# Gate units and latent products of an attention layer in one stage

**Trace summary.** One profiled execution on the slowest core, in us unless ns is written; L12 is line 12 of the kernel. 1 busy time (PEld: TensorE's weight loads), 2 busy tenths in 40 slices (PEclk: granted clock), 3 DMA queues, 4 the chain that ended last, 5 costly groups with the idle time before them and its releaser, 6 DMA issues. The chain is left out here.

```text
span 3050.1 us, 37218 instructions
## 1 busy us (share of the span) xinstructions
PE 2644.0 (87%) x13026; PEld 2118.9 (69%) x13026; DVE 1467.0 (48%) x2662; ACT 1177.7 (39%) x1674; POOL 429.7 (14%) x388
## 2 busy tenths in 40 slices
PE   4999699989639999999549999788897988899996
PEld 3887666659638888888437887477897765555586
DVE  3542721122329999999550330666422035555522
ACT  5222411111107777877341351232413134344431
POOL 0000000000022222222100351132210000112220
PEclk8999899999659999999769999899998988999998
DMA  3110112102129999999452691656621221000121
GB/s 94 35 49 21 32 46 54 35 28 84 65 72 403 381 379 380 378 383 388 191 160 82 169 279 42 166 128 159 148 91 35 79 55 28 8 15 16 39 94 63
DMA packets 270046, 408.21 MB, mean 134 GB/s; under 512 B 93051, under 2 KB 186875, under 8 KB 269788
## 3 DMA queue, kind: packets, MB, share of 16 engines
q1 hardware_dynamic: 237200, 334.50, 33.2%
q0 software_dynamic: 21296, 54.63, 5.7%
q10 hardware_dynamic: 11420, 17.32, 1.9%
HBM read 354.88 MB, written 66.49 MB: 138 GB/s over the span
## 5 line engine op out<-in xcount | busy, mean ns | idle before, releaser
L3132 ACT ACTIVATE lattn_pT<-ps 128x512 f32<-128x512 f32 (+1 forms) x160 | 91.9, 575 | 185.1 <-PE ps L3075 184.1
L157 DVE TENSOR_TENSOR moe_wd_low<-moe_wd_raw,moe_wd_high 128x1024 fp32r<-128x1024 f32 x128 | 150.6, 1216 | 8.4 <-ACT moe_wd_high L1386 8.4
L3089 PE MATMUL ps<-lattn_pT,c_v 128*65 128x512 f32 (+3 forms) x384 | 149.7, 485 | 0.0
L157 DVE TENSOR_TENSOR moe_wg_low<-moe_wg_raw,moe_wg_high 128x1024 fp32r<-128x1024 f32 x128 | 148.0, 1217 | 2.5 <-ACT moe_wg_high L1386 2.3
L157 DVE TENSOR_TENSOR moe_wu_low<-moe_wu_raw,moe_wu_high 128x1024 fp32r<-128x1024 f32 x128 | 147.8, 1214 | 0.1
L150 PE MATMUL ps<-ab_h,abp_w 128*128 128x512 f32 x336 | 134.9, 401 | 3.5 <-DVE abp_w L157 3.5
L151 PE MATMUL ps<-ab_h,abp_w 128*128 128x512 f32 x336 | 134.2, 399 | 0.0
L152 PE MATMUL ps<-ab_h,abp_w 128*128 128x512 f32 x336 | 134.0, 399 | 0.0
L1386 ACT ACTIVATE moe_wd_high<-moe_wd_raw 128x1024 fp32r<-128x1024 f32 x128 | 128.1, 1052 | 0.0
L318 PE MATMUL ps<-ident,n_h 128*128 128x128 f32 x256 | 36.7, 317 | 103.7 <-DVE n_h L292 60.8
L2327 PE MATMUL ps<-att_qx,att_kx 65*128 65x256 f32 (+1 forms) x512 | 112.5, 352 | 15.1 <-DVE att_sT L2522 15.1
(11 more groups left out here) (527 smaller groups left out, 7649.0 us busy)
## 6 DMA issues: line engine op xcount, KB each, us to landing
moe_wg_raw<-in_w_e_gate_dram SPq DMA_DIRECT2D x128, 512.0 KB
moe_wu_raw<-in_w_e_up_dram SPq DMA_DIRECT2D x128, 512.0 KB
moe_wd_raw<-in_w_e_down_dram SPq DMA_DIRECT2D x128, 512.0 KB
qk_parts<-abp_high POOLq DMA_DIRECT2D x58, 256.0 KB, 12.1
qk_parts<-abp_full POOLq DMA_DIRECT2D x58, 256.0 KB, 12.0
abp_raw<-in_ab_w_in_dram SPq DMA_DIRECT2D x22, 512.0 KB, 5.3
proj_w_raw<-in_w_in_dram SPq DMA_DIRECT2D x20, 512.0 KB
merge_raw<-in_w_in_dram SPq DMA_DIRECT2D x16, 512.0 KB
```

Source lines behind the costliest of these rows:

```text
L157: return dve.tensor_tensor(low, x, high.bitcast(F32), ALU.subtract)
L3089: mm = pe.matmul(ps[0:C_V + 1, acc + half, q0 + skip - half * HALF:HALF], v, pT[:, g % SUMS, off + skip:off + n], start=(b == 0), stop=(j ...
L3132: act.activation(pT[:, g % SUMS, 0:total], ps[:, 4 + g % 2, 0:total], ACT.Exp, scale=C_SCALE).then_inc(e_done, 1)
```

**Starting point.**

| what | before |
|---|---|
| median of 3 runs | 3058.4 us (3054.71 to 3066.36) |
| profiled execution | 3051.82 us |
| its span in the trace | 3050.1 us |
| TensorE busy in the span | 2644.0 us (87%) |
| VectorE busy | 1467.0 us (48%) |
| ScalarE busy | 1177.7 us (39%) |
| mean granted TensorE clock | 0.932 |

**Task.**

```python
def mla_layer(h, positions, w_in, q_norm, w_qb, kv_norm, w_kvb, w_out):
    splits = list(np.cumsum([C_Q_RANK, C_KV_RANK, C_ROPE]))     # 256, 128, 32
    c_q, c_kv, k_pe, z = jnp.split(h @ w_in, splits, axis=-1)   # z: 1024 columns, the gate
    q = (rmsnorm_2(c_q, q_norm) @ w_qb).reshape(b, s, C_HEADS, C_NOPE + C_ROPE)
    kv = (rmsnorm_2(c_kv, kv_norm) @ w_kvb).reshape(b, s, C_HEADS, C_NOPE + C_V)
    ...
    k_pe = rope(k_pe[:, :, None], cos, sin)[:, :, 0]
    ...
    return (o * jax.nn.silu(z)) @ w_out
```

**Change tried.** One function `gate_latents` replaces `gate` and `latents`. TensorE runs gate units 0 to 11, then the eight tiles of latent products, then gate units 12 to 15, then the transposes. The latents' weights are loaded and split between the first gate units; ScalarE and VectorE do norms, tables and rotation in program order before the last four units' activations. The gate's weight buffers are placed over tiles (`wkv`, `cqT`, `ckvT`, `kT`) that are written later, so `wkv` is loaded after unit 13. The store of X stands after the first three gate loads.

```diff
...
-def gate(nc, K, h, oT, w_in, col, tag, x_dram):
...
-def latents(nc, K, C, h, w_in, q_norm, kv_norm, positions, inv_freq):
+def gate_latents(nc, K, C, h, oT, w_in, q_norm, kv_norm, positions, inv_freq, x_dram):
...
-        n_loads = 5
+        raw_loaded, w_high, w_split = [sc.sem("raw0"), sc.sem("raw1")], sc.sem("lat_high"), sc.sem("lat_split")
+        n_loads = 4
+        wkv_loaded = sc.sem("wkv_loaded")
+        x_stored, done, out_sem = sc.sem("x_stored"), sc.sem("done"), sc.sem("out")
+        stride = (C["cqT_at"] - C["wkv_at"]) // 4
+        apart = nc.alloc_sbuf_tensor_at("gate_w", [P, 2, stride], F32R, offset=C["wkv_at"])
+        gw = apart[:, :, 0:2 * KT * P].rearrange("p s (a k c) -> p s a k c", a=2, k=KT)
+        graw = nc.alloc_sbuf_tensor_at("gate_raw", [P, 3, KT, P], F32, offset=C["ckvT_at"])
+        W = {"raw": graw, "w": gw, "slots": 2, "loaded": [sc.sem(f"w{i}") for i in range(3)], "high": sc.sem("w_high"), "split": sc.sem("w_split"),
+             "used": done, "used_at": [2 * n + 2 for n in range(KT)], "steps": [16 * (n // 3 + 1) for n in range(KT)]}
+        UNITS, EARLY = 2 * KT, 12
         with nc.Block() as block:
             @block.sync
             def _(sp):
-                for k in range(KT):
+                def load_gate(j):
+                    if j >= 3:
+                        sp.wait_ge(W["split"], j - 2)
+                    sp.dma_start(graw[:, j % 3, :, :], tiled_rows(w_in[:, C_LAT + j * P:C_LAT + (j + 1) * P])).then_inc(W["loaded"][j % 3], 16)
+
+                def load_latent(k):
                     if k >= 2:
                         sp.wait_ge(w_split, k - 1)
                     sp.dma_start(raw[:, k % 2, :], w_in[k * P:(k + 1) * P, 0:C_LAT]).then_inc(raw_loaded[k % 2], 16)
+
+                for j in range(3):
+                    load_gate(j)
+                for t in range(NT):
+                    sp.dma_start(x_dram[t * P:(t + 1) * P, :], K["X"][:, t, :]).then_inc(x_stored, 16)
+                load_gate(3)
+                load_latent(0)
+                load_latent(1)
                 sp.dma_start(pos_i[:, :], positions.rearrange("(t p) -> p t", p=P)).then_inc(loaded, 16)
                 sp.dma_start(fr[:, :], inv_freq.partition_broadcast(P)).then_inc(loaded, 16)
                 sp.dma_start(gq[:, :], q_norm.rearrange("(k p) -> p k", p=P)).then_inc(loaded, 16)
                 sp.dma_start(gkv[:, :], kv_norm.rearrange("(k p) -> p k", p=P)).then_inc(loaded, 16)
-                sp.dma_start(C["wkv"][:, :], C["w_kvb"]).then_inc(loaded, 16)
+                load_gate(4)
+                load_gate(5)
+                load_latent(2)
+                load_latent(3)
+                load_gate(6)
+                load_latent(4)
+                load_latent(5)
+                load_gate(7)
+                load_latent(6)
+                load_latent(7)
+                sp.wait_ge(done, 2 * 6 + 2)
+                sp.dma_start(C["wkv"][:, :], C["w_kvb"]).then_inc(wkv_loaded, 16)
+                sp.wait_ge(wkv_loaded, 16)
+                sp.wait_ge(x_stored, 16 * NT)
 
             @block.tensor
             def _(pe):
+                def gate(u):
+                    j, half = u // 2, u % 2
+                    pe.wait_ge(W["split"], j + 1)
+                    cols = slice(half * HALF, (half + 1) * HALF)
+                    for k in range(KT):
+                        mm = multiply_split(pe, ps[:, u % 8, :], (gw[:, j % 2, 0, k, :], gw[:, j % 2, 1, k, :]), (h[:, 0, k, cols], h[:, 1, k, cols]),
+                                            k == 0, k == KT - 1)
+                    mm.then_inc(done, 1)
+
+                for u in range(EARLY):
+                    if u >= 8:
+                        pe.wait_ge(out_sem, u - 7)
+                    gate(u)
+                pe.wait_ge(w_split, KT)
                 for t in range(NT):
+                    pe.wait_ge(out_sem, 8 + t + 1 if t < EARLY - 8 else EARLY)
                     cols = slice(t * P, (t + 1) * P)
                     for k in range(KT):
-                        if t == 0:
-                            pe.wait_ge(w_split, k + 1)
                         mm = multiply_split(pe, ps[:, t, 0:C_LAT], (h[:, 0, k, cols], h[:, 1, k, cols]), (w[:, 0, k, :], w[:, 1, k, :]), k == 0, k == KT - 1)
                     mm.then_inc(made, 1)
+                for u in range(EARLY, UNITS):
+                    pe.wait_ge(copied, u % 8 + 1)
+                    gate(u)
                 pe.wait_ge(copied, NT)
                 pe.wait_ge(roped, 1)
                 for t in range(NT):
                     pe.wait_ge(scaled, 2 * t + 2)
+                    if t >= 4:
+                        pe.wait_ge(out_sem, EARLY + t - 4 + 1)
                     for j in range(3):
                         pe.transpose(ps[:, t, j * P:(j + 1) * P], ck[:, t, j * P:(j + 1) * P], ident[:, :])
                     pe.transpose(ps[0:C_QK, t, 3 * P:4 * P], kp[:, t, :], ident[:, :]).then_inc(turned, 1)
 
             @block.scalar
             def _(act):
-                for k in range(KT):
-                    act.wait_ge(raw_loaded[k % 2], 16 * (k // 2 + 1))
-                    act.activation(w[:, 0, k, :], raw[:, k % 2, :], ACT.Copy).then_inc(w_high, 1)
+                def gate(u):
+                    act.wait_ge(done, u + 1)
+                    if u % 2 == 1 and u // 2 + 2 < KT:
+                        high_weights(act, W, u // 2 + 2)
+                    act.activation(oT[:, u // 2, (u % 2) * HALF:(u % 2 + 1) * HALF], ps[:, u % 8, :], ACT.Silu).then_inc(out_sem, 1)
+
+                high_weights(act, W, 0)
+                high_weights(act, W, 1)
+                for u in range(EARLY):
+                    gate(u)
+                    if 1 <= u <= KT:
+                        k = u - 1
+                        act.wait_ge(raw_loaded[k % 2], 16 * (k // 2 + 1))
+                        act.activation(w[:, 0, k, :], raw[:, k % 2, :], ACT.Copy).then_inc(w_high, 1)
+                act.wait_ge(x_stored, 16 * NT)
                 act.wait_ge(ang_ready, 1)
                 act.activation(sn[:, :, :], red[:, :, :], ACT.Sin).then_inc(tables, 1)
                 act.activation(cs[:, :, :], mag[:, :, :], ACT.Sin).then_inc(tables, 1)
...
                 act.activation(std[:, :, :], var[:, :, :], ACT.Sqrt).then_inc(std_ready, 1)
+                for u in range(EARLY, UNITS):
+                    gate(u)
                 for t in range(NT):
                     act.wait_ge(turned, t + 1)
                     for j in range(2):
...
                 link.n = 1
-                for k in range(KT):
-                    dve.wait_ge(w_high, k + 1)
-                    low_part(dve, w[:, 1, k, :], raw[:, k % 2, :], w[:, 0, k, :]).then_inc(w_split, 1)
+                low_weights(dve, W, 0)
+                low_weights(dve, W, 1)
+                for u in range(EARLY):
+                    if u % 2 == 1 and u // 2 + 2 < KT:
+                        low_weights(dve, W, u // 2 + 2)
+                    if 1 <= u <= KT:
+                        k = u - 1
+                        dve.wait_ge(w_high, k + 1)
+                        low_part(dve, w[:, 1, k, :], raw[:, k % 2, :], w[:, 0, k, :]).then_inc(w_split, 1)
                 dve.wait_ge(loaded, 16 * n_loads)
...
                     norm_transpose(nc, K, A["norm_w_2"][1], "n4", halves=h)
-                    gate(nc, K, h, oT, w_c, C_LAT, "cz", x4_dram)
-                    latents(nc, K, C, h, w_c, A["c_q_norm_2"][0], A["c_kv_norm_2"][0], A["positions_2"][0], inv_freq)
+                    gate_latents(nc, K, C, h, oT, w_c, A["c_q_norm_2"][0], A["c_kv_norm_2"][0], A["positions_2"][0], inv_freq, x4_dram)
```

More of the change, by code:

```diff
@@ L2614, in latents @@
         sc = Scope(nc, ctx, "lat")
-        raw = sc.sb("raw", [P, 2, C_LAT])
-        w = sc.sb("w", [P, 2, KT, C_LAT], F32R)
+        raw = sc.sb("lat_raw", [P, 2, C_LAT])
+        w = sc.sb("lat_w", [P, 2, KT, C_LAT], F32R)
         ck = K["X"][:, :, 0:C_LAT]
@@ L2628, in latents @@
         cs, sn = C["cos"], C["sin"]
-        raw_loaded, w_high, w_split = [sc.sem("raw0"), sc.sem("raw1")], sc.sem("w_high"), sc.sem("w_split")
-        n_loads = 5
+        raw_loaded, w_high, w_split = [sc.sem("raw0"), sc.sem("raw1")], sc.sem("lat_high"), sc.sem("lat_split")
[9 more added lines that the diff above has]
+        UNITS, EARLY = 2 * KT, 12
         with nc.Block() as block:
```

**After the run.** The kernel now needs 0.72% less time.

The changed kernel takes 3038.33 us (median of 7 runs, 3032.45 to 3042.82); the kernel before takes 3058.40 us (median of 7 runs, 3051.99 to 3068.75). The ratio is 0.9928, with a 95% interval of 0.9913 to 0.9942: 20.1 us less by the medians, against a forecast of 3039 us. The profiled execution of the changed kernel has a span of 3031.8 us, against 3050.1 us before.

The account below looks back on a forecast made before the run. TensorE was taken to set the pace where the change acts. Savings of 5.5, 9.7 and 4.0 us sum to 19.2 us off the kernel before (measured 3058.40 us), giving a forecast of 3039 us, range 3031 to 3048.

Parts of the forecast that it names:

- The hole between gate and latents: After the last gate product TensorE stands while the latents' weights are loaded and split; loading during the gate saves 5.5 us.
- The latent products: Eight tiles took 46.0 us; fed at once and at full clock they should take 36.2, saving 9.7 us.
- The norms under the last gate units: Sums of squares, root, rotation and scaling, 5.2 us, vanish under four gate units; 1.2 us of transposes stays; worth 4.0 us.
- the tail from the first turned copy to the next stage: After the first copy of the turned latents, the 9.9 us to the next stage were to stay unchanged.
- Nothing taken off for the stores of X: Rows stored to DRAM may hold ScalarE at its second unit; two units of weights in hand should cover it, no deduction.
- The way to slower: Waiting for loads near the seventh unit leaves about a hundred matmuls at 0.42 us, giving 3062 us; chance of slower 0.04.
- A gate unit: In the gate, 16 units of 24 matmuls run without a break at about 5.45 us each; all are kept.
- The rival: At the boundary between the two stages, ending one and starting the next cost the time; merging alone gives the gain; no chance given.

**Why the prediction was right, and which term was mis-sized.**

The main cause of the gain, about 20 us of 3058 (ratio 0.9928, 0.9913 to 0.9942), is that TensorE no longer waits for the latents' weights. With only their load and split put back behind the first twelve gate units, in the merged stage and with no barrier, the kernel took 3051.4 us (ratio to the kernel before 0.9971, 0.9955 to 0.9986), 13 us of the gain gone; from the first gate product to the next stage's first product it then took 148.5 us, against 134.6 in the changed kernel and 155.6 in the kernel before. The second cause is the four gate units laid over the norms: with those bare as well, the kernel took 3060.9 us (ratio 0.9999, 0.9987 to 1.0011), no gain at all.

- **The hole between gate and latents, forecast 5.5 us.** From the last gate product to the first latent product 5.91 us passed before and 0.23 after: 5.68 saved. With the weights loaded late inside one stage it was 4.16, so 3.9 us are load and split. The other 1.75 us belong to what the merge took away there, the end and start of a stage.

- **The latent products, forecast 9.7 us.** They took 45.56 us from first to last start before and 35.87 after: 9.69 saved. The prediction gave this to being fed at once and to the full clock, without dividing it. The trace divides it: before, the first 18 matmuls took 10.95 us (2441.93 to 2452.88), against 3.4 at the later step of 0.188 us, so 7.6 us were lost while weights came in pairs of rows. TensorE stood for 3.6 of these (1.25, 1.14 and 1.22 us ahead of the later pairs) and ran its matmuls at the slower step in the rest. The other 2.1 us are the slow step of 0.345 us after that. It was the arrival of the pairs and not the clock that set the time of the starved part: with the weights late in the merged stage the first matmuls there were faster (the first lasted 0.43 us instead of 0.72; granted clock of the part 0.54, against 0.50 before), the wait for the second pair was longer (1.81 us instead of 1.25), and the part still took 10.9 us (2425.98 to 2436.88). The Trainium skill's page "Trainium Kernel Development and Optimization", section "Best Practices", advises overlapping DMA with compute by double buffering. The run with late weights bears this out in part: it had two buffers too, but their loads began only as the products needed them, and the latents took 45.35 us, with TensorE standing for 4.3 us between the pairs.

- **The norms under the last gate units, forecast 4.0 us.** This term was mis-sized: from the last product to the next stage 15.46 us passed before and 10.22 after, 5.24 saved. The step that failed is that the tail from the first turned copy to the next stage, 9.9 us, would stay. It measured 9.28 us, because VectorE sets its length and the prediction counted VectorE's scaling only up to the first turned copy. VectorE's copies of the eight turned tiles took 7.22 us before and after. Before, it was still scaling rows until 2494.98, so its copies began 1.85 us after the first turned copy; with the scaling done under the gate units they began 0.73 us after it. Of these 1.12 us the end of the merged stage gave 0.51 back: from VectorE's last copy to the next stage's first product 1.35 us passed instead of 0.84, and 1.34 or 1.35 in every other run of the merged stage. The larger set of semaphores to clear there may be why, which was not tried. Ahead of the tail 4.63 us were saved and not 4.0, as the wait of 4.07 us for scaled latents is gone and the first round of transposes took 0.69 us to the first copy instead of 1.13, at a granted clock of 1.00 and not 0.55. The faster transposes of the other tiles shortened nothing: in the two kernels with all sixteen gate units ahead of the latents the transposes took 6.05 and 4.99 us from first to last start, and the tail 10.40 us in both.

  With only those four units moved ahead of the latents the wait of 4.07 us was back, VectorE's copies began 1.86 us after the first turned copy again, and this end took 15.96 us instead of 10.22, so the sheltering is worth 5.7 us in the trace. By the times of whole runs that kernel was only 1.5 us slower by the ratios (0.9933 against 0.9928), with intervals that overlap.

- **Nothing taken off for the stores of X.** They now stand ahead of the fourth gate weight and the first latent rows, and ScalarE might have been held for those. That did not happen. TensorE's timeline has no wait between its first gate product and its last; ScalarE rounded the first latent rows at 2364.05, right behind its second unit's activation at 2363.57, so the rows were there when it came to them.

- **The way to slower, a wait for loads near the seventh unit after which the clock falls and stays low.** It did not come: there was no such wait, and the granted clock was 1.00 from 2354 to 2474.5 us, behind the slow matmuls at the start.

The terms add to 19.2 us as forecast and 20.6 as measured, with another 0.45 us from a shorter slow start of the gate: 21.06 us in that part of the trace. A gate unit was put at 5.45 us, which is the pace of the later ones; all sixteen took 88.68 us before, 5.54 each, as the first matmuls are slow, but no term rests on it. The medians show 20.1 us, and the forecast of 3039 us stands beside 3038.3. That they lie within a microsecond is partly luck: the terms came out 1.9 us larger than forecast, and single executions of the changed kernel spread from 3032.45 to 3042.82 us. The rival, that merging two stages is itself the gain, falls: one stage with both orders undone was 1.1 us shorter than the two stages (154.52 against 155.61) and no faster as a whole.

**What to carry to other kernels.**

When a stage's first products wait for weights that come in small pieces, look for earlier products in the same program whose engines are free, and load and split under them; it was worth 13 us here, most of it spent in the first output tile and not in the visible gap ahead of it. A serial tail of norms is sheltered by keeping back some independent products for it: here 21.8 us of products covered 6.5 us of rotation, statistics and scaling on VectorE, and fewer units were not tried. Ask of every engine in such a tail when it comes free, since VectorE's copies, held back by its own scaling in the kernel before, set the end of this one. Merging the stages gave about one microsecond in this part of the trace and no gain that shows in the time of the whole; the order of the work inside gave the rest.

**What was not expected of the hardware.**

The same gate began with a different number of slow matmuls from trace to trace: eight with steps near 0.43 us in the kernel before, six in the changed one, thirteen in the kernel with all gate units ahead of the latents, all after TensorE had stood for 11.5 to 12.5 us. Between six and thirteen lie about 1.4 us, nearly the 1.5 us by which the gate products of these two kernels differed. The Trainium skill's page "TensorE: Matmul & The Clock Gate", section "What's actually happening", says that the number of slow matmuls at a start varies from run to run; these three traces, each of another kernel with the same gate, agree.

A larger scatter lies in code that no run touched. The products of the earlier attention layer (the tile `att_qx`, 512 matmuls) ran from the first to the last start as follows, in the kernel before and in the merged stage with the weights late and the norms bare:

```profile
L2327 PE MATMUL ps<-att_qx,att_kx x512: 271/377/767, 1972.1 to 2219.3; 65*128 65x256 f32 x101, 65*128 65x128 f32 x70
```

```profile
L2327 PE MATMUL ps<-att_qx,att_kx x512: 271/378/763, 1971.8 to 2228.4; 65*128 65x256 f32 x101, 65*128 65x128 f32 x70
```

That is 247.2 and 256.6 us; the changed kernel's trace has 247.3, and the other two runs of the merged stage 254.6 and 254.2. The granted clock of the window from 1972 to 2219 us was 0.94 and 0.89:

```profile
1972.00:2219.00 247.00, 216.51 (x1285) 0.94 0.63 145
```

```profile
1972.00:2219.00 247.00, 217.47 (x1222) 0.89 0.61 144
```

Nine microseconds of scatter before the changed stage is entered are more than any single term of this change but the latents' products, so the terms were read from the first gate product to the next stage, and the times of whole runs were left to decide only the larger ones. Whether the clock there is a cause or follows from longer waits was not tried. The two shorter times are from the traces of the first two kernels and the three longer ones from later runs, so it also stays open whether they differ by the execution or by something else that set the two groups of runs apart.
